# The prompt's heads of attention moved from the input projection to the stages of cached values

**Profiler page.** How to read it: one execution, slowest core, us unless ns; L and a number is a source line. 1 busy time by engine, 2 the same in 40 slices (tenths; PEclk the granted TensorE clock), 3 DMA queues, 4 the chain that set the end, 5 groups by cost and what they waited for, 6 DMA issues and landing times.

```text
span 856.9 us, 17109 instructions
## 1 busy us (share of the span) xinstructions
PE 823.8 (96%) x6808; PEld 737.4 (86%) x6808; DVE 470.3 (55%) x723; ACT 340.3 (40%) x477; POOL 256.1 (30%) x311
## 2 busy tenths in 40 slices
PE   7899999999999999999998989989999999999997
PEld 7889999999999899887666666569799999999996
DVE  2462643443335678435799988349744444453454
ACT  3253233233123684455354242454753333333240
POOL 2000300000001409999999999102000000000030
PEclk9999999999999999999999999999999999999997
DMA  9997778776955525248999999999244444544421
GB/s 296 349 311 255 239 251 290 242 250 230 350 200 189 167 98 176 99 148 276 374 357 369 338 353 355 354 353 377 82 143 148 149 147 151 183 144 154 135 74 62
DMA packets 159795, 197.47 MB, mean 230 GB/s; under 512 B 12099, under 2 KB 133177, under 8 KB 159717
## 3 DMA queue, kind: packets, MB, share of 16 engines
q1 hardware_dynamic: 150637, 187.94, 65.3%
q10 hardware_dynamic: 8800, 8.43, 3.1%
q0 software_dynamic: 288, 0.14, 0.1%
HBM read 193.67 MB, written 3.17 MB: 230 GB/s over the span
## 4 chain that ended last, share of the span: by engine, by line
PE 81%; DVE 8%; DMA 4%; ACT 2%; issue 2%; SPq 1%; POOL 1%; DVEq 0%; ACTq 0%; POOLq 0%
PE bank L1929 18%; PE bank L1931 18%; PE bank L1930 18%; PE bank L2198 6%; PE bank L2223 3%; PE bank L1844 2%; PE bank L2325 2%; DMA aland<-in_w_ada 2%; DMA araw<-in_w_ada 1%; DVE kT L1612 1%; PE bank L2045 1%; PE bank L1961 1%; DMA araw<-in_cache_v 1%; DVE wlo L1252 1%; PE bank L1874 1%
## 5 line engine op out<-in xcount | busy, mean ns | idle before, releaser
L1252 DVE TENSOR_TENSOR wlo<-raw,whi 128x2048 fp32r<-128x2048 f32 (+1 forms) x74 | 170.4, 2304 | 214.0 <-ACT whi L829 213.8
L1929 PE MATMUL bank<-mh,whi 128*128 128x320 f32 x768 | 239.5, 312 | 0.0
L1931 PE MATMUL bank<-mh,wlo 128*128 128x320 f32 x768 | 237.4, 309 | 0.0
L1930 PE MATMUL bank<-ml,whi 128*128 128x320 f32 x768 | 237.4, 309 | 0.0
L829 ACT CAST whi<-raw 128x2048 fp32r<-128x2048 f32 (+1 forms) x74 | 137.3, 1856 | 195.2 <-PE bank L1931 191.3
L1929 PEld LDWEIGHTS bank<-mh,whi 128*128 128x128 f32 x768 | 144.3, 188 | 5.1 <-issue 5.0
L1930 PEld LDWEIGHTS bank<-ml,whi 128*128 128x128 f32 x768 | 144.3, 188 | 0.1
L1931 PEld LDWEIGHTS bank<-mh,wlo 128*128 128x128 f32 x768 | 144.3, 188 | 0.0
L1929 PE MATMUL bank<-hh,whi 128*128 128x320 f32 x352 | 110.0, 313 | 0.0
L1931 PE MATMUL bank<-hh,wlo 128*128 128x320 f32 x352 | 108.8, 309 | 0.0
L1930 PE MATMUL bank<-hl,whi 128*128 128x320 f32 x352 | 108.8, 309 | 0.0
(11 more groups left out here) (312 smaller groups left out, 1151.3 us busy)
## 6 DMA issues: line engine op xcount, KB each, us to landing
araw<-in_w_ada SPq DMA_DIRECT2D x24, 1024.0 KB, 6.6
raw<-in_ffn_wg SPq DMA_DIRECT2D x19, 1024.0 KB, 8.9
raw<-in_ffn_wu SPq DMA_DIRECT2D x19, 1024.0 KB, 7.0
raw<-in_ffn_wd SPq DMA_DIRECT2D x16, 1024.0 KB, 4.9
raw<-in_cache_k SPq DMA_DIRECT2D x56, 256.0 KB, 4.9
raw<-in_cache_v SPq DMA_DIRECT2D x42, 256.0 KB, 7.0
raw<-in_w_in SPq DMA_DIRECT2D x10, 1024.0 KB, 5.2
aland<-in_w_ada SPq DMA_DIRECT2D x8, 1024.0 KB, 11.5
```

The source lines that it names most:

```text
L1252: dve.tensor_tensor(wl(slot_w(phase, u))[:, 0:size], landed(phase, u)[:, 0:size], wh(slot_w(phase, u))[:, 0:size].bitcast(F32), ALU.subtra ...
L1929: pe.matmul(bank[:, b, 0:T], wh(slot)[:, c], h_, start=(start and n == 0), stop=False)
L1930: pe.matmul(bank[:, b, 0:T], wh(slot)[:, c], l_, start=False, stop=False)
L1931: ins = pe.matmul(bank[:, b, 0:T], wl(slot)[:, c], h_, start=False, stop=(stop and n == len(parts) - 1))
```

**Old kernel.**

- median of 3 runs: 855.24 us (855.16 to 855.95)
- the profiled execution: 858.68 us, span 856.9 us
- TensorE busy: 823.8 us (96%)
- VectorE, ScalarE, GpSimd busy: 470.3, 340.3 and 256.1 us
- HBM read: 193.67 MB
- one tap of chunk 0 on VectorE, prompt and samples, 402 to 600 us: 515 + 537 ns
- one head on VectorE: scores, two maxima, reciprocal, two scalings: 545 + 286 + 408 + 163 + 415 + 405 ns

**Task.**

```python
def _project(h, w_in):
    u = h @ w_in
    q, k, v, ga, gb = jnp.split(u, [ATTN_WIDTH, 2 * ATTN_WIDTH, 3 * ATTN_WIDTH, 3 * ATTN_WIDTH + CONV_CH], axis=-1)
    return _split_heads(q), _split_heads(k), _split_heads(v), ga * jax.nn.sigmoid(gb)
...
        def mixer_prompt(h, l=l):
            q, k, v, glu = _project(h, w_in[l])
            attn = _moba_prompt(q, k, v, slopes)
            buf = jnp.pad(glu, ((0, 0), (CONV_K - 1, 0), (0, 0)))
            conv = _conv_branch(buf, w_dw[l], b_dw[l], gn_g[l], gn_b[l])
            return _merge(attn, conv, beta_attn[l], beta_conv[l], w_out[l]), (k, v, glu[:, -(CONV_K - 1):])
...
        def mixer_sample(h, l=l):
            q, k, v, glu = _project(h, w_in[l])
            attn = _moba_sample(q, k, v, cache_k[l], cache_v[l], page_table, slopes)
            buf = jnp.concatenate([state_conv[l].astype(glu.dtype), glu], axis=1)
            conv = _conv_branch(buf, w_dw[l], b_dw[l], gn_g[l], gn_b[l])
```

**Modification.** The heads leave the slots of the projection. Heads 0 to 3 go between the chunks of values 0 (`next_pair(1)`), heads 4 to 7 between those of values 1 (`next_pair(2)`), on all three engines; their rows of scores have two buffers instead of three, and their transposed probabilities one instead of two. All 31 taps of chunk 0 are done in the projection (12 before), where VectorE had the heads. VectorE takes 10 taps of chunk 3 instead of 6. One of the ten page buffers now lies over the projection's last rows and chunk 0 of the convolution, so its first load waits for these, and the order of the first loads is changed for it.

```diff
-THIRD = 6
+THIRD = 10
+KV_ISSUE = [0, 1, 2, 3, 4, 5, 7, 6, 8, 10, 11, 9] + list(range(12, 64))
+UT_PAD = 178
...
-def head_scored(slot):
-
-    return slot - 10 if 10 <= slot < 14 else slot - 12 if 16 <= slot < 20 else None
...
-            kvu = sb("kvu", [P, UMAX], F32, scope)
...
-            uT = sb("uT", [P, 12, T], F32, scope)
-            cbuf = sb("cbuf", [P, NCC, CB], F32, scope)
+            mix = sb("mix", [P, 12 * T + UT_PAD + NCC * CB], F32, scope)
...
+        kvu = mix[:, 8 * T:8 * T + UMAX]
...
-        ppT = pT[:, 0:768].rearrange("p (a c) -> p a c", a=2)
+        ppT = rows[:, :, :].rearrange("p a c -> p (a c)")[:, 0:3 * P]
...
-            for kvi in range(KVN):
+            for kvi in KV_ISSUE:
...
                 else:
-                    sp.wait_ge(ps_mm, NH)
                     sp.wait_ge(tok_t, 8)
-                    sp.wait_ge(q_ready, 1)
+                    sp.wait_ge(conv_prompt, TAPS)
+                    sp.wait_ge(conv_sample, TAPS)
+                    sp.wait_ge(gl_t, 1)
+                    sp.wait_ge(gs_copy, 1)
...
+                if j < 3:
+                    prompt_exp(4 * j - 4)
+                    prompt_exp(4 * j - 3)
                 probs(j)
+                if j < 3:
+                    prompt_turned(4 * j - 4)
+                    prompt_turned(4 * j - 3)
+                    prompt_exp(4 * j - 2)
+                    prompt_exp(4 * j - 1)
+                    prompt_out(2 * j - 2)
+                    prompt_turned(4 * j - 2)
+                    prompt_turned(4 * j - 1)
+                    prompt_out(2 * j - 1)
...
-                    if slot in (6, 8):
+                    if slot in (6, 8, 10, 12, 14):
...
-                        first_taps(3 * slot - 18, 3 * slot - 12)
-                    if head_scored(slot - 1) is not None:
-                        prompt_probs(head_scored(slot - 1))
-                    if head_scored(slot) is not None:
-                        prompt_scores(head_scored(slot))
+                        first_taps(3 * slot - 18, 3 * slot - 12 if slot < 14 else TAPS)
...
                 if j > 1:
-                    between = {6: lambda: own_added(j)}
-                    if j == 2:
-                        for n, k in enumerate((1, 3, 5, 7)):
-                            between[k] = lambda n=n: first_taps(17 + n, 18 + n)
-                    keys_high(j, between)
+                    keys_high(j, {6: lambda: own_added(j)})
                 score_chunk(j, 3)
+                if j < 3:
+                    prompt_scores(4 * j - 4)
                 blocks_chosen(j)
                 blocks_added(j, 0)
+                if j < 3:
+                    prompt_scores(4 * j - 3)
+                    prompt_probs(4 * j - 4)
                 bias_ready(j)
                 blocks_added(j, 1).then_inc(eb_ready, 1)
                 if j < 3:
-                    first_taps(*((12, 17), (21, 25))[j - 1])
+                    prompt_probs(4 * j - 3)
+                    prompt_scores(4 * j - 2)
+                    prompt_scores(4 * j - 1)
...
                 sums_ready(j)
+                if j < 3:
+                    prompt_probs(4 * j - 2)
+                    prompt_probs(4 * j - 1)
                 if j == 1:
                     dve.wait_ge(glu_ready, NCC)
                     conv_taps(3, 0, THIRD, third_prompt, third_sample)
-                if j == 2:
-                    first_taps(25, TAPS)
...
-                    prompt_steps(slot)
...
                 if j > 1:
+                    pe.wait_ge(pv_out, 2 * j - 2)
                     pair_keys(j)
...
+                a = 4 * j - 4
...
+                    if k == 0:
+                        if j > 1:
+                            gate_sum(j)
+                        if j < 3:
+                            prompt_qk(a)
+                    if k == 2:
+                        if j == 1:
+                            own_turned(0)
+                        if j < 3:
+                            prompt_qk(a + 1)
+                    if k == 4:
+                        max_swap(j)
+                    if k == 5 and j < 3:
+                        prompt_turn(a)
+                        prompt_qk(a + 2)
+                    if k == 6:
+                        if j < 3:
+                            prompt_pv(a)
+                            prompt_turn(a + 1)
+                            prompt_qk(a + 3)
+                        else:
+                            group_means()
+                    if k == 7:
+                        prob_sum(j)
+                        if j < 3:
+                            prompt_pv(a + 1)
+                            prompt_turn(a + 2)
+
+                pair_values(j - 1, {k: lambda k=k: step(k) for k in range(8)})
+                if j < 3:
+                    prompt_pv(a + 2)
+                    prompt_turn(a + 3)
+                    prompt_pv(a + 3)
```

More of the change, by code:

```diff
@@ L320, in build @@
         with ExitStack() as scope:
-            kvu = sb("kvu", [P, UMAX], F32, scope)
-        with ExitStack() as scope:
-            uT = sb("uT", [P, 12, T], F32, scope)
-            cbuf = sb("cbuf", [P, NCC, CB], F32, scope)
+            mix = sb("mix", [P, 12 * T + UT_PAD + NCC * CB], F32, scope)
             s_odd = sb("s_odd", [P, 2, PAST // 2 + NS], F32, scope)
@@ L343, in build @@
             ri = sb("ri", [P, 2, 2], F32, scope)
-            ps_ = sb("ps_", [P, 3, 3 * P], F32, scope)
+            ps_ = sb("ps_", [P, 2, 3 * P], F32, scope)
+            acc = sb("acc", [P, 2, 2 * P], F32, scope)
             pm = sb("pm", [P, 3, 2], F32, scope)
@@ L347, in build @@
             pr = sb("pr", [P, 3, 2], F32, scope)
-        acc = ps_[:, 0:2, 0:2 * P]
+        uT = mix[:, 0:12 * T].rearrange("p (c t) -> p c t", t=T)
+        cbuf = mix[:, 12 * T + UT_PAD:12 * T + UT_PAD + NCC * CB].rearrange("p (c k) -> p c k", k=CB)
+        kvu = mix[:, 8 * T:8 * T + UMAX]
         s_two = (s_even[:, 0:PAST + 2 * NS].rearrange("p (b c) -> p b c", b=2), s_odd[:, :, :])
@@ L382, in kv_raw @@
             if k >= 8:
-                return (kvm, kvu)[k - 8][:, :]
+                return kvm[:, :] if k == 8 else kvu
             return raw[:, k, :] if k < RING else (araw, kvw)[k // 2 - 2][:, k % 2, :]
@@ L642, in load_wout_rows @@
                              cols(i["w_out"], slice(0, 2 * UC))[:, WOUT_ROWS[u]:WOUT_ROWS[u] + 4, :]).then_inc(wo_in[u], 16)
-            for kvi in range(KVN):
+            for kvi in KV_ISSUE:
                 cache, j, k = kv_chunk(kvi)
-                if kvi == RING + 2:
+                if kvi == 12:
                     store_keys()
@@ L1027, in prompt_exp @@
                 for q, (a, b) in enumerate(((0, P), (P, 3 * P))):
-                    ins = act.activation(ps_[:, h % 3, a:b], ps_[:, h % 3, a:b], ACT.Exp, bias=pm[:, h % 3, q:q + 1],
-                                         accum_out=pz[:, h % 3, q:q + 1])
+                    ins = act.activation(ps_[:, h % 2, a:b], ps_[:, h % 2, a:b], ACT.Exp, bias=pm[:, h % 2, q:q + 1],
+                                         accum_out=pz[:, h % 2, q:q + 1])
                 ins.then_inc(pexp, 1)
@@ L1033, in prompt_turned @@
                 act.wait_ge(pp_t, h + 1)
-                if h >= 2:
-                    act.wait_ge(pv_mm, h - 1)
-                act.copy(ppT[:, h % 2, :], bank[:, 7, 0:384]).then_inc(pp_out, 1)
+                if h:
+                    act.wait_ge(pv_mm, h)
+                act.copy(ppT, bank[:, 1, 0:384]).then_inc(pp_out, 1)
             def prompt_out(m):
                 act.wait_ge(pv_mm, 2 * m + 2)
-                act.copy(yT[:, m, 0:SEQ], bank[:, 5, 256:512]).then_inc(pv_out, 1)
+                act.copy(yT[:, m, 0:SEQ], bank[:, 2, 0:256]).then_inc(pv_out, 1)
             for u, b in enumerate(WIN_ORDER):
@@ L1053, in _ @@
                     elif c < 12:
-                        act.copy(uT[:, c + 4 if c < 8 else c - 4, :], src).then_inc(u_out, 1)
-                    if head_done(slot - 1) in (1, 3, 5, 7):
-                        prompt_out(head_done(slot - 1) // 2)
-                    if head_scored(slot - 1) is not None:
-                        prompt_exp(head_scored(slot - 1))
+                        act.copy(uT[:, c, :], src).then_inc(u_out, 1)
                     if cc and u + 3 < WIN[2] - 1:
@@ L1074, in _, with glu_tokens @@
                         queries_spread()
[L1075 to L1092, removed]
+            def glu_tokens():
+                act.wait_ge(glu_ready, NCC)
+                act.copy(gsam.rearrange("p c (b t) -> p c b t", b=DB),
+                         cbuf[:, :, ST + SEQ:CB].rearrange("p c (b k) -> p c b k", b=DB)[:, :, :, ST:SB]).then_inc(gs_copy, 1)
             def last_page(j, k, page):
@@ L1178, in _ @@
             act.wait_ge(ld_pages, 16)
-            keys_low(0, {k: lambda k=k: last_heads(k) for k in range(4)})
+            keys_low(0, {1: glu_tokens, 3: glu_rows})
```

(46 more changed lines are left out.)

**Predicted.** The prediction took TensorE to bound the input projection, and DMA and VectorE to be full in the stages of cached values. Its terms, -18 + 18 + 5 - 4 - 6 = -5 us, gave 850 us, range 842 to 859.

**Effect.** Run time stayed within half a per cent, up by 0.5%.

The changed kernel took 860.88 us (median of 10 runs, 857.25 to 872.33) against 855.6 us for the kernel before: a ratio of 1.005, with a 95% interval of 1.0034 to 1.0066, or 2.9 to 5.6 us more. The ratio, which comes from the single runs and not from the two medians, leaves out one disturbed run of the changed kernel (872.33 us).

The account below looks back on a forecast made before the run.

Parts of the forecast that it names:

- The projection was expected to end 18 us sooner: Input projection, taken as bound by TensorE: without the heads it and the bulk of page loads come about 18 us sooner.
- the price of the heads in the stages of cached values: Two stages of cached values: the heads' 18 us come back, plus 5 us of handoffs, less about 4 us idle.
- 5 us of handoffs: Two stages with heads: passing a head among three engines adds an estimated 5 us.
- 4 us of idle time that the heads would fill: Stages of cached values: TensorE idles 3.8 us from 480 to 500 us; idle time takes up about 4 us of handoffs.
- VectorE was counted as even by its sum: VectorE: gives up 19 taps, 20 us; takes eight heads, 18 us, and four taps of the fourth chunk; about even.
- Earlier loads were to remove some 6 us of the wait for the last values: Last values: 8.73 us of DMA wait on the chain, of which loads begun earlier should remove some 6 us.
- a DMA share near 1.0 was read as full: Stages of cached values, 480 to 500 us: DMA share 0.99, taken as full, as was VectorE at 19.39 us.
- The case that the forecast gave for a slower kernel: Two stages with heads: in-order waits stall TensorE 8 us in each, earlier loads find buffers in use; 860 us, slower 0.27.

**Why the prediction was wrong.**

The forecast was 850 us in a range of 842 to 859; the kernel took 860.88 us, 1.005 times the kernel before.

The main cause: the heads moved from a stretch where TensorE was busy throughout into two stages where it was already busy for 16 to 19 of 20 us, so nothing was gained by the work itself, and in the new place TensorE waited on VectorE and ran at half its clock behind the waits. The projection and the first keys became 15.9 us shorter, the two stages 24.8 us longer. Without the heads the changed kernel took 844.4 us; the heads add 16.5 us to that. With the same work in another order on VectorE and ScalarE, so that the first head's probabilities come early enough, the kernel took 856.0 us, level with the kernel before (857.15 us beside it): the loss hangs on that order.

- The projection was expected to end 18 us sooner with the heads gone. It ended 14.7 us sooner, and the first values began 15.9 us sooner. The mechanism was right and the size 2 to 3 us too large.
- The step that failed was the price of the heads in the stages of cached values, taken as 18 us of work and 5 us of handoffs, less 4 us of idle time that the heads would fill: 19 us. It measured 14.7 + 10.1 = 24.8 us. The work was sized rightly: 2.1 us of TensorE a head (0.47 us for the transposes, 0.85 for the scores, 0.80 for the values, by the starts of its rows at full clock), 8.5 us in the first stage and 17 us in both. The handoffs were not. In the first stage the four waits before heads' steps (1.85, 0.34, 0.22 and 0.57 us) make 3.0 us; and the clock the rest, 3.3 us by the run in which three filler products stood in place of the long wait (the stage took 24.8 us instead of 28.0, and the kernel 858.6 us). In the second stage the four waits make 2.9 us as well; it grew less, since it had 2.7 us of waits and a slow clock of its own before, so there some idle time was filled, as forecast. The longest wait of the second stage:

```profile
495.26 0.55 PE L2128 MATMUL bank<-con,ps_ 128*128 128x128 f32 x3 [1.94 <-DVE ps_ L1543]
```

- The clock was not in the forecast at all. In the first stage, after a stretch in which TensorE was busy for 0.23 of 2 us it was granted 0.50 of its clock for six us, that is 1.2 GHz, and 16 products took 1.93 us instead of 1.07. By the Trainium skill, "TensorE: Matmul & The Clock Gate", Part 1 (The HAM clock gate), the clock is gated between these two levels by how busy TensorE has been; this trace agrees, with 0.50 and 1.00. But the kernel before loses clock too, behind waits of TensorE of 1.41 us at 498 us and 2.17 us for the last values:

```profile
500.00:520.00 20.00, 19.32 (x202) 15.25 (x202) 15.88 (x25) 8.65 (x12) 19.33 (x26) 0.91 1.06 378
...
560.00:580.00 20.00, 18.62 (x161) 13.93 (x162) 8.83 (x11) 9.74 (x17) 0.00 (x0) 0.91 1.09 354
```

  The mean granted clock over the runs is 0.993 for either kernel, and in runs of an equal mean clock, 0.995, the changed kernel took 858.0 to 860.6 us and the kernel before 856.1 to 856.8. So the clock explains a good part of how the two stages grew, but as a whole the two kernels differ little in it: what the changed kernel loses there it is in part spared later.
- VectorE was counted as even by its sum (20 us of taps out, 18 us of heads and four taps in). The sum says nothing of order: TensorE waits for no tap in these stages, only at times for what stands behind one, while it waits for each head's probabilities, and the first head's stood behind 1.86 us of block terms and the next head's scores.
- Earlier loads were to remove some 6 us of the wait for the last values. From the start of the last values to the attention channels of the output projection it was 24.27 us before and 20.39 us after, 3.9 us less: the wait for DMA of 2.17 us on TensorE is gone, and with it the slow clock behind it, where 16 products had taken 1.91 us instead of 1.07. Right in kind, a third smaller.
- The page loads ran ahead and then had to wait for buffers. The waits of the loads' queue for TensorE from 340 to 640 us (us in total, times, longest), before:

```profile
SPq L488 <- PE bank L2325: 3.2, 1, 3.2
SPq L505 <- PE bank L2325: 3.2, 3, 1.5
SPq L488 <- PE bank L2198: 1.2, 1, 1.2
SPq L490 <- PE bank L2198: 0.5, 1, 0.5
```

  and after:

```profile
SPq L477 <- PE bank L2293: 11.0, 3, 6.6
SPq L477 <- PE bank L2167: 10.4, 4, 7.2
SPq L492 <- PE bank L2293: 9.9, 4, 3.5
SPq L475 <- PE bank L2293: 2.0, 2, 1.9
```

  8.1 us became 33.3 us: a DMA share near 1.0 was read as full, but with the heads in these stages the loads waited for TensorE and not TensorE for the loads.
- The case that the forecast gave for a slower kernel was 860 us, by in-order waits that stall TensorE for 8 us in each stage and leave the earlier loads without buffers. Its kind was right, but that its time was met is partly luck: the waits were 3 us in each stage, and the slow clock and the two smaller gains (15.9 us for 18, 3.9 us for 6) made up the rest.

What stays open: the reordered kernel still waits 4.1 us for head steps in the two stages, and whether a better order would bring it under the kernel before was not tried; nor was VectorE's order changed without ScalarE's.

**What to carry to other kernels.**

Before work is moved into a stage for its idle share, look at who has no time left there: a full DMA share beside a TensorE that is busy for 16 to 19 of 20 us is no room for 17 us of TensorE work. When steps that hand over among three engines replace work that waits for nobody, sum the time each in-order engine needs up to the handoff, not over the stage; here a wait of 1.85 us cost 3.3 us more through the clock. And a second floor can lie just under the first: the kernel before took 6 us less without its heads, the changed kernel without them 13 us less. In the kernel before GpSimd's convolution was only 5 us from being waited for (it ended at 538.6 us, TensorE came at 543.3), and without the heads TensorE waited 9.0 us for it.

**What the runs showed of the hardware that was not expected.**

VectorE's scaling of 256 columns of a head's probabilities took 0.34 us in some places and 1.02 us in others. Two of them on VectorE's timeline of the changed kernel:

```profile
494.87 0.34 DVE L1543 TENSOR_SCALAR ps_<-ps_,pr 128x256 f32<-128x256 f32 x1
...
496.79 1.02 DVE L1543 TENSOR_SCALAR ps_<-ps_,pr 128x256 f32<-128x256 f32 x1
```

and the sum that GpSimd begins at the same time as the second:

```profile
496.79 0.87 POOL L790 TENSOR_TENSOR yT<-yT,tmp 128x320 f32<-128x320 f32 x1
```

The scaling of 128 columns just before TensorE's long wait ended (0.93 us, from 440.27 us, where the quick ones took 0.29) also began together with such a sum. Of the 16 scalings of the eight heads four took 0.87 to 1.02 us, and each of these began within 0.1 us of a sum on GpSimd; the others took 0.29 to 0.59 us. By the Trainium skill, "GPSIMD Engine Reference", section 1 (Specifications), GpSimd shares its interfaces to SBUF with VectorE and contends with VectorE instructions that run in a 2-port mode or have two inputs in SBUF. The rows fit that, but no row shows the mode of the scalings and no run took GpSimd's work away, so it is not shown.
